# A diffusion backbone layer on eight cores: weight order, row-group fill, scan split and the prompts' gated sums

### Which function is being tuned?

```python
def token_mixer(h, s0_f, s0_b, grid_w, lp):
    z = h @ lp['w_in'] + lp['b_in']
    u_a, u_b, g_a, g_b = split(z)            # 1024, 512, 1024, 1024 columns
    y_f, sf = s5_direction(u_a, s0_f, ..., reverse=False)   # diagonal state-space scan
    y_b, sb = s5_direction(u_a, s0_b, ..., reverse=True)
    v = jax.nn.gelu(y_f + y_b)
    v = v * jax.nn.sigmoid(v @ lp['w_glu'] + lp['b_glu'])
    ya = v @ lp['w_proj_a']
    yb = pool_mix(u_b, lp['w_pool'], lp['pool_scale'], grid_w) @ lp['w_proj_b']
    merged = jax.nn.sigmoid(g_a) * ya + jax.nn.sigmoid(g_b) * yb
    return merged @ lp['w_out'] + lp['b_out'], sf, sb

def trunk_layer(x, mod, s0_f, s0_b, grid_w, lp):             # mod = silu(c) @ w_ada + b_ada
    h = layer_norm(x) * (1.0 + mod[:, 1]) + mod[:, 0]
    tm, sf, sb = token_mixer(h, s0_f, s0_b, grid_w, lp)
    x = layer_norm(DEEPNORM_ALPHA * x + mod[:, 2] * tm, lp['ln1_g'], lp['ln1_b'])
    h2 = layer_norm(x) * (1.0 + mod[:, 4]) + mod[:, 3]
    f = jnp.square(jax.nn.relu(h2 @ lp['w_mlp1'] + lp['b_mlp1'])) @ lp['w_mlp2'] + lp['b_mlp2']
    x = layer_norm(DEEPNORM_ALPHA * x + mod[:, 5] * f, lp['ln2_g'], lp['ln2_b'])
    return x, sf, sb
# D_MODEL 1024, D_FF 4096, 32 prompts of 256 tokens, 8 samples of 1024 tokens; the outputs are
# the prompts' rows, the samples' rows and the prompts' final scan states
```

### What was edited?

- `weight_tiles`: the ada tiles 8 and 9 come after the output weights and no longer between the projection weights; tile 5 comes one group later, tiles 6 and 7 stay in order, one to a group; tile 11 comes after three dense tiles. The products `ada2` and the gate rows follow: gates after pair 8 instead of pair 4.
- GpSimd adds the bias to row tiles 2 to 7 after it has asked for both output tiles (before: between the requests).
- 16 instead of 12 dense products stand between the two row groups.
- The prompts' pairs 0 to 7 carry three scan steps each instead of two, so that 52 instead of 44 steps lie before the output products.
- The sums of gated output and row tile (`xj` + `tmpr`) of the prompts are made by VectorE right after each gated output, and not by GpSimd.

```diff
--- before.py
+++ after.py
@@ -22,17 +22,17 @@
...
 XSEM = tuple(range(8)) + tuple(range(8))
-KEEP_AT = {("glu", 8): (0,), ("glu", 12): (1,), ("proj", 1): (2,), ("proj", 3): (3,), ("proj", 5): (4,), ("proj", 7): (5,), ("proj", 9): (6,),
-           ("proj", 11): (7,), ("proj", 13): (8,), ("proj", 15): (9,), ("J", 0): (10,),
-           **{("w1", 3 * b - 21): (b,) for b in range(11, 29)}, ("w1", 64): (29, 30, 31)}
-
-ADA_AT = ((4, 5), (6,), (7,), (8, 9))
-ADA_P = {1: (0,), 3: (1,), 7: (2,), 11: (3,), 15: (4, 5)}
+KEEP_AT = {("glu", 8): (0,), ("glu", 12): (1,), ("proj", 1): (2,), ("proj", 2): (3,), ("proj", 3): (4,), ("proj", 5): (5,), ("proj", 6): (6,),
+           ("proj", 7): (7,), ("proj", 9): (8,), ("proj", 11): (9,), ("proj", 13): (10,), ("proj", 15): (11,), ("J", 0): (12,),
+           ("w1", 16): (13, 14), **{("w1", 3 * b - 27): (b,) for b in range(15, 31)}, ("w1", 64): (31,)}
+
+ADA_AT = ((4,), (5,), (6,), (7,))
+ADA_P = {3: (0,), 7: (1,), 11: (2,), 15: (3,)}
 S5_PLACE = ("s5", 1)
...
 J_MOD = 10
-W1_FIRST = (12, 16)
+W1_FIRST = (16, 16)
 OWN_PLACE = [(1, "pb", 2)] + [(1, q, 3) for q in ("ga", "pa", "gb", "pb")] + [(1, "out", 0), (1, "out", 1)]
@@ -141,8 +141,10 @@
...
             t += [((1, "ub"), dr.w_ub[0], 4096)]
-            t += [(("ada", w), dr.w_ada[w], 4096) for w in range(10, 12)]
-        t += [((hf, "w1", w), dr.w1[w], 4096) for w in ((4, 5, 6, 0, 1, 2, 3, 7) if hf == 0 else range(8))]
+            t += [(("ada", w), dr.w_ada[w], 4096) for w in range(8, 11)]
+            t += [((0, "w1", w), dr.w1[w], 4096) for w in (4, 5, 6)]
+            t += [(("ada", 11), dr.w_ada[11], 4096)]
+        t += [((hf, "w1", w), dr.w1[w], 4096) for w in ((0, 1, 2, 3, 7) if hf == 0 else range(8))]
         t += [((hf, "w2", w), dr.w2[w], 4096) for w in range(4)]
@@ -179,7 +181,7 @@
...
 
-    first = (range(16, 28), range(16))[hf]
+    first = ([*range(16, 28), *range(4)], range(16))[hf]
     return [(m, th) for th in range(2) for m in first] + [(m, th) for m in range(32) if m not in first for th in range(2)]
@@ -271,18 +273,22 @@
...
                     use("ada2", 0, k, k + 1)
-                if p == 4:
+                if p == 8:
                     use("gt", 0, 0, 1)
...
         if hf == 0:
+            use("ada2", 0, 4, 6)
             use("ub", 1, 0, 8)
-            use("ada2", 0, 6, 8)
         use("J", hf, 0, 8)
...
             pooling(1)
-        use("w1", hf, 0, W1_FIRST[hf])
+            use("ada2", 0, 6, 7)
+        use("w1", hf, 0, 12)
+        if hf == 0:
+            use("ada2", 0, 7, 8)
+        use("w1", hf, 12, W1_FIRST[hf])
         use("J", hf, 8, 16)
@@ -813,7 +819,7 @@
...
             load_v(gb)
-        load_to(tile_no["ada", 5] + 1)
+        load_to(tile_no["ada", 4] + 1)
 
@@ -830,16 +836,14 @@
...
         row = 0
-        for i in range(tile_no["ada", 5] + 1, tile_no[0, "w2", 7] + 1):
+        for i in range(tile_no["ada", 4] + 1, tile_no[0, "w2", 7] + 1):
             load_to(i + 1)
-            for key, steps in (((0, "pb", 3), (9, 10)), (("ada", 8), (11, 12)), ((0, "out", 0), (13, 14)), ((0, "out", 1), (15, 16))):
+            for key, steps in (((0, "pb", 3), (9, 10)), ((0, "out", 1), (12, 13, 13, 14, 15, 16))):
                 if i == tile_no[key]:
...
                         row += 1
-            if i == tile_no["ada", 10]:
-                add_out(0, 0, 8)
             if i == tile_no[0, "w2", 3]:
@@ -1149,9 +1153,9 @@
...
                 e.wait_ge(hs_in, 16)
+                ada2(4)
+                ada2(5)
                 ub(1, hTr[0], 0, 8)
-                ada2(6)
-                ada2(7)
             def w1(lo, hi):
@@ -1164,7 +1168,11 @@
...
                 pooling(1)
-            w1(0, W1_FIRST[hf])
+                ada2(6)
+            w1(0, 12)
+            if hf == 0:
+                ada2(7)
+            w1(12, W1_FIRST[hf])
             transposes("J", hf, 1, xj[hf], (ln_done["J2"], 8 * hf + 8))
@@ -1536,6 +1544,7 @@
...
                 normed_j(7)
+                w1_squared(12, 16)
 
@@ -1563,7 +1572,7 @@
...
                 keep(("proj", p))
-                if hf == 0 and p == 5:
+                if hf == 0 and p == 9:
                     e.wait_ge(*full_at("gt", 0, 0))
@@ -1921,6 +1930,11 @@
...
                     evicted(e.tensor_tensor(out=tr[:, c], in0=b[:], in1=gate1[hf][:, c], op=ALU.mult), "out", hf, 2 * tb + w)
+                if hf == 0:
+                    for w in range(2):
+                        e.wait_ge(*free_at("out", 0, 2 * tb + w))
+                    e.wait_ge(xa1_made, tb + 1)
+                    e.tensor_tensor(out=xj[0][tb][:], in0=xj[0][tb][:], in1=tr[:], op=ALU.add).then_inc(r_made, 1)
 
@@ -1957,6 +1971,11 @@
...
                 scales("J2", 0, 1)
+                ada2(4)
+                ada2(5)
+                for k in range(2, 6):
+                    e.wait_ge(*free_at("ada2", 0, k))
+                e.tensor_scalar(out=mder[:, 1], in0=modT[:, 32:40, :], scalar1=1.0, scalar2=None, op0=ALU.add).then_inc(mod_made, 1)
                 stats2(2)
@@ -1968,14 +1987,12 @@
...
                 ub(1, 6, 8)
-                ada2(6)
-                ada2(7)
-                gates(1)
                 stats1(4)
...
                 pooling(1)
+                ada2(6)
                 stats2(4)
@@ -1992,6 +2009,8 @@
...
                 scales("J2", 0, 7)
+                ada2(7)
+                gates(1)
 
@@ -2021,19 +2040,16 @@
...
                 if hf == 0:
-                    scan_steps(12 + 2 * p, 14 + 2 * p)
+                    scan_steps(12 + 2 * p + min(p, 8), 14 + 2 * p + min(p + 1, 8))
                     for k in ADA_P.get(p, ()):
                         ada2(k)
-                    if p == 3:
+                    if p == 7:
                         gates(0)
...
             if hf == 0:
-                for k in range(2, 6):
-                    e.wait_ge(*free_at("ada2", 0, k))
-                e.tensor_scalar(out=mder[:, 1], in0=modT[:, 32:40, :], scalar1=1.0, scalar2=None, op0=ALU.add).then_inc(mod_made, 1)
                 e.wait_ge(mg_step, 16)
@@ -2046,7 +2062,7 @@
...
             if hf == 0:
-                scan_steps(44, 128)
+                scan_steps(52, 128)
             else:
...
```

### What does the profiler show before the change?

One profiled execution on the slowest core, in us unless ns is written; L12 is line 12 of the kernel. 1 busy time (PEld: TensorE's weight loads), 2 busy tenths in 40 slices (PEclk: granted clock), 3 DMA queues, 4 the chain that ended last, 5 costly groups with the idle time before them and its releaser, 6 DMA issues.

```text
span 1243.9 us, 20825 instructions; the slowest of 8 cores (1219.9 to 1243.9 us)
## 1 busy us (share of the span) xinstructions
PE 1013.9 (82%) x6573; PEld 519.0 (42%) x6666; DVE 760.7 (61%) x1572; ACT 503.4 (40%) x725; POOL 313.7 (25%) x316
## 2 busy tenths in 40 slices
PE   0297577079998969587998979989999798999996
PEld 0254443056444434344443445434443344444442
DVE  7897788923565887777778401566338752462177
ACT  3376686434632211277884101134214475330000
POOL 2486769500011335200005000011054300033000
PEclk9998778579999989698999989989999999999998
DMA  8896738996577675784964396599946416634524
GB/s 210 188 266 166 157 114 151 175 315 190 110 162 141 121 161 147 144 196 85 196 117 147 86 210 152 110 232 198 210 125 115 123 68 179 110 68 119 102 51 85
DMA packets 100059, 186.54 MB, mean 150 GB/s; under 512 B 56752, under 2 KB 64752, under 8 KB 91632
## 3 DMA queue, kind: packets, MB, share of 16 engines
q0 software_dynamic: 15936, 78.42, 36.9%
q1 hardware_dynamic: 67728, 92.94, 26.4%
q10 hardware_dynamic: 16288, 13.83, 3.6%
HBM read 221.38 MB, written 40.08 MB: 210 GB/s over the span
## 4 chain that ended last, share of the span: by engine, by line
PE 43%; DVE 18%; DMA 13%; issue 10%; SPq 10%; ACT 4%; DVEq 1%; ACTq 0%; POOL 0%; POOLq 0%
PE psum L896 18%; SPq L527 10%; PE psum L1195 10%; PE psum L1184 4%; DVE T1S L1874 2%; DVE RS L1878 2%; DVE T1S L1871 2%; PE psum L1108 2%; DMA x1s<-xj 2%; DMA yout<-xf 2%; DVE T2S L1872 2%; DMA Cm<-cmat 2%; DMA u<-uaT 2%; PE psum L890 2%; DMA v<-YgS 1%
## 5 line engine op out<-in xcount | busy, mean ns | idle before, releaser
L896 PE MATMUL psum<-h2T,wring 128*128 128x512 bf16 x1002 | 221.9, 381 | 10.0 <-ACT h2T L1233 9.0
L1195 PE MATMUL psum<-wring,hid 128*128 128x512 bf16 x750 | 169.6, 386 | 7.9 <-ACT hid L1460 3.4
L896 PEld LDWEIGHTS psum<-h2T,wring 128*128 128x128 bf16 x1024 | 100.4, 98 | 130.5 <-issue 11.9
L1195 PEld LDWEIGHTS psum<-wring,hid 128*128 128x128 bf16 x768 | 75.5, 99 | 99.6 <-issue 13.6
L1473 ACT ACTIVATE rl<-psum,bias 128x512 f32<-128x512 f32 x128 | 87.2, 683 | 70.8 <-PE psum L896 65.0
L2073 DVE TENSOR_TENSOR rl<-psum,gate 128x512 f32<-128x512 f32 x32 | 22.1, 690 | 139.9 <-PE psum L1195 129.7
L749 POOL DMA_DIRECT2D wring<-w x32 | 17.1, 536 | 350.9 <-PE psum L896 243.0
L896 PE MATMUL psum<-hTP,wring 128*128 128x512 bf16 x371 | 88.3, 391 | 8.0 <-DMA wring<-w_pb 4.7
L2055 DVE TENSOR_TENSOR hid<-rl 128x512 bf16<-128x512 f32 x48 | 41.8, 883 | 57.2 <-ACT rl L1473 57.2
L1560 ACT ACTIVATE sig<-psum,bias 128x512 f32<-128x512 f32 x32 | 22.0, 687 | 106.2 <-PE psum L896 94.9
L1874 DVE TENSOR_TENSOR T1S<-T1S,T2S 128x128 f32<-128x128 f32 x128 | 55.6, 435 | 13.4
(11 more groups left out here) (240 smaller groups left out, 1959.0 us busy)
## 6 DMA issues: line engine op xcount, KB each, us to landing
wring<-w POOLq DMA_DIRECT2D x32, 1024.0 KB, 10.7
wring<-w_ada POOLq DMA_DIRECT2D x12, 1024.0 KB, 11.1
xsl<-xin SPq DMA_DIRECT2D x16, 512.0 KB, 12.4
xj<-xin SPq DMA_DIRECT2D x128, 64.0 KB, 2.7
x1s<-xj SPq DMA_DIRECT2D x16, 512.0 KB, 3.5
xf<-x1s SPq DMA_DIRECT2D x16, 512.0 KB, 7.5
yout<-xf SPq DMA_DIRECT2D x124, 64.0 KB, 23.6
wy<-WYb ACTq DMA_DIRECT2D x16, 256.0 KB, 4.4
```

The costliest lines, as they stand in the source:

```text
L896: t = e.matmul(b[:], lhsT=wv[:, k, cols], rhs=rhs[:, k, ts], start=(k == 0), stop=(k == nk - 1))
L1195: t = e.matmul(b[:], lhsT=hid[:, 8 * ks + k, tb * 128:(tb + 1) * 128], rhs=wv[:, k, :], start=(ks == 0 and k == 0), stop=(ks == 3 and k == 7))
```

### What were the times without the change?

| | |
|---|---|
| time, median of 3 runs | 1255.05 us (1248.6 to 1264.14) |
| the profiled execution's own time | 1245.01 us |
| span of its slowest core | 1243.9 us (the cores: 1219.9 to 1243.9) |
| TensorE matmuls busy | 1013.9 us, 82% |
| VectorE busy | 760.7 us, 61% |
| ScalarE busy | 503.4 us, 40% |
| GpSimd busy | 313.7 us, 25% |
| prompts' pairs of projections end; output products start, after a load (chain of waits) | 452 us, 465 us |

### What happened to the run time?

New time over old: 0.9944, so faster.

| | before | changed |
|---|---|---|
| median of 16 runs | 1255.36 us | 1246.71 us |
| ratio to before | 1 | 0.9944, 95% interval 0.992 to 0.9968 |
| profiled execution's own time | 1245.01 us | 1243.27 us |
| its slowest core | core 0, 1243.9 us | core 1, 1242.1 us |

The ratio is 7.0 us of 1255.36, interval 4.0 to 10.0: faster, by about half of the 13 us forecast.

What follows compares the result with a forecast made beforehand. The prediction looked to TensorE's waits for output weights and normalised rows between the prompts' gated projections and dense layer; 7 + 6 - 3 + 3 = 13 us off 1255 gave 1242 us, range 1228 to 1257.

Steps and rivals of the forecast that it cites:

- 7 of the 9.3 us for the output weights: Start of the prompts' output products: requesting the second output tile before the bias adds saves 7 of TensorE's 9.3 us wait.
- the late request: Before the output products: the second output tile is asked for only after GpSimd's bias adds for steps 13 and 14.
- 6 us from the fill: Between the prompts' two row groups: four more dense products, 7.0 us of work, fill TensorE's idle time, gaining 6 us.
- 3 us lost by the sums on VectorE: Before the first row group: eight adds on VectorE, 10.2 us, partly offset by fewer GpSimd collisions, net loss 3 us.
- 3 us from the scan steps moved forward: Second product's start: eight scan steps moved into the pairs end the scan sooner, taking out perhaps 3 us.
- The way to the other side: Pairs and first row group: full VectorE stalls TensorE on banks, adds make the group 7 us late; about 1262 us.

### Why was the prediction right in its range and wrong in its terms?

The time, 1246.7 us, lies in the stated range of 1228 to 1257 us, and the forecast, a gain of under 2%, came true. The forecast gain was 13 us and the measured one 7.0 us. The sum was made of four terms, and the term that carries the outcome was not among them, so that the time came out in the range is in part luck.

**The main cause: the second group of pairs no longer waits for its weights.** The 16 pairs of projection products take their weights in four groups. Before, two ada tiles stood in the queue ahead of the second group's weights; the requests waited for room in the ring until 367 us, and TensorE stood idle 1.9 to 4.7 us for the last of them on each of the eight cores, 3.8 to 4.7 us on the four that end last. With one ada tile the requests went out at 349 us and no core waited. First pair to first output product fell from 106.4 to 102.2 us on the mean of the cores. The new order of the weights and of GpSimd's requests alone, without the fill, the scan split and the sums, gave 4.5 us (ratio 0.9964, interval 0.994 to 0.9987), and its pairs took 101.6 us. With ada tile 5 put back into the first group (and tiles 6 and 7 a group sooner) the full change lost 3.8 us again (ratio 0.9974 against 0.9944, overlapping intervals), the wait was back on every core, and its pairs took 107.5 us. The prediction read the pairs' stretch only for VectorE's free time and didn't look for TensorE's waits there, though the chain of waits of the kernel before has an 8 us load of `w_pb` at 368 us.

**"7 of the 9.3 us for the output weights": this term was mis-sized; it is about 1 us.** The prediction had the output products start sooner and counted most of TensorE's wait as saved. The wait went, but what follows is the first group of four row tiles, which VectorE makes, and VectorE had lost less by the wait than TensorE. Before, it made its first gated output 8.9 us after the first output product and then, on the slowest core, stood idle only 5.15 us for the second:

```profile
468.52 0.69 DVE L1923 TENSOR_TENSOR tmpr<-psum,gate 128x512 f32<-128x512 f32 x1 [5.15 <-PE psum L1124]
```

In the changed kernel TensorE doesn't stop, but VectorE gets to its first gated output only after 10.8 us, still busy with the last pairs and scan steps, and then has the sums to make. From there it needed 45 us to the fourth row tile's store. That store was issued 55.8 to 56.1 us after the first output product in the changed kernel, and 53.5 to 56.3 us before. So the first group came 68.0 us after the first output product before and 67.5 us in the changed kernel. TensorE's 9.3 us wait for weights turned into a longer wait for rows, 12.2 to 15.7 us on seven cores. With the new order of weights and requests alone, and no sum on VectorE, it was 67.0 us. The reason given for the late request was wrong as well: the prediction put it down to bias adds that GpSimd made first, but the request waited for a place in the ring, and with the bias adds alone moved behind it, the kernel took as long as before (ratio 1.0002).

What comes last ahead of the first group is, moreover, not VectorE but the store of the fourth row tile beside the dense weights. ScalarE's timeline of core 4 in the changed kernel:

```profile
502.80 1.24 ACT L1234 ACTIVATE xj<-xj,lnsJ 128x1024 f32<-128x1024 f32 x1 [0.70 <-DVE lnsJ L1655]
516.16 1.24 ACT L1234 ACTIVATE xj<-xj,lnsJ 128x1024 f32<-128x1024 f32 x1 [7.46 <-DMA x1s<-xj]
```

and GpSimd's of that core, which asked for two dense tiles and an ada tile just then:

```profile
505.25 0.53 POOL L755 DMA_DIRECT2D wring<-w  x1 [26.77 <-PE psum L1003]
506.11 0.54 POOL L755 DMA_DIRECT2D wring<-w  x1 [0.34 <-issue]
506.64 0.54 POOL L755 DMA_DIRECT2D wring<-w_ada  x1
```

Seven of the eight cores show this wait for the store (6.7 to 10.1 us). On these the dense tile was asked for about 0.5 us ahead of the store, and the store landed 9.6 to 13.0 us after its issue. On core 1 the store went out first, by 0.7 us; it landed in 2.9 us, and the first group came 62.5 us after the first output product, against 67.2 to 70.6 us on the others. Store and dense request of core 1:

```profile
506.54 0.32 SPq L533 DMA_DIRECT2D x1s<-xj  x1
507.25 0.53 POOL L755 DMA_DIRECT2D wring<-w  x1 [27.91 <-PE psum L1003]
```

This points to the weights slowing the store, and the DMA's share of 1.03 from 512 to 524 us on core 4 fits. No run was made with their order changed, and core 1 didn't end sooner for it (1242.1 us, the slowest).

**"6 us from the fill": this step failed; it gave nothing.** The fill is the four more dense products between the two row groups, 7 us of work put where TensorE had waited. With 12 products between the groups instead of 16 the changed kernel took the same time (ratio 0.9945 against 0.9944), and the stretch from the first group to the second dense product was 2.1 us shorter, 141.1 against 143.2 us (1.5 us on the cores with equal clocks). There are three reasons. First, little was left to fill: with 12 products TensorE waited 3.1 us ahead of the second group on each core, not the 7.5 us of the kernel before. Second, ScalarE squares the extra products before it modulates the second group's rows. It began to modulate 1.6 to 4.7 us after the transposes began (1.2 us before), so transposes to next dense product took 8.1 us on the mean of the cores, and 7.4 us with 12 products. ScalarE's timeline of core 1, where the transposes began at 557.87 us:

```profile
560.29 0.63 ACT L1468 ACTIVATE hid<-rl 128x512 bf16<-128x512 f32 x1
560.83 5.45 ACT L1241 ACTIVATE h2T<-psum,modT,mder 128x512 bf16<-128x512 f32 x8
```

TensorE then waits 3.6 to 4.9 us for them, 1.5 to 2.2 us before. Third, the products behind that wait run in part at the lower of TensorE's two clocks. Core 5 of the changed kernel stood idle 3.56 us, and this is the stretch after it:

```profile
560.00:566.00 6.00, 6.00 (x23) 2.44 (x22) 4.58 (x18) 3.44 (x5) 0.00 (x0) 0.76 0.69 194
566.00:572.00 6.00, 6.00 (x29) 2.74 (x28) 4.58 (x18) 5.33 (x9) 0.53 (x1) 1.00 1.04 404
```

The granted clock was 0.76 there, a stretch partly at 1.2 and partly at 2.4 GHz, and 23 matmuls were made in the time of 29. The Trainium skill, TensorE: Matmul & The Clock Gate, section "What's actually happening", says that the clock is halved by a gate that follows how busy the array has been; the trace agrees here, 0.76 behind the idle time and 1.00 after it. Idle time is not the only thing that lowers it: cores 0 to 3 of this execution show 0.94 from 580 to 645 us, with TensorE busy throughout. Before, the idle time came ahead of the transposes, and these ran slow (5.70 us on core 5 instead of 3.66). That had cost little, as ScalarE's modulation ends what follows: transposes to next dense product took 7.5 us then and 7.3 us now on that core. Now the idle time comes ahead of the dense products.

ScalarE may hold up the stage's end too, but this isn't shown by a run of its own. Copies of scan states are placed six products sooner in this stage, and ScalarE waits for VectorE to make them: on core 5 seven waits, 7.0 us in sum. The second dense product waits for ScalarE 3.2 to 6.5 us over the eight cores instead of 3.4, most on core 5:

```profile
ACT ZS L1223 <- DVE RS L1887: 7.0, 7, 1.3
PE psum L1203 <- ACT hid L1468: 6.5, 1, 6.5
```

**"3 us lost by the sums on VectorE": right in direction, a third of the size.** Giving the sums back to GpSimd brought the first group 0.8 us sooner (1.5 us if core 1 with its quick store is left out) and left the time where it was (ratio 0.9932, interval 0.9895 to 0.997). Eight sums took 1.23 us each, 9.8 us, and collisions with GpSimd's sums, up to 1.9 us each, went. The Trainium skill, SBUF — State Buffer, section "SBUF: two separate sides", describes these as an exclusive lock between VectorE operations with two inputs in SBUF and GpSimd operations that read it. The rows agree: 3.17 us against 1.28 for the affine operation, while evictions out of PSUM kept their 0.69 us.

**"3 us from the scan steps moved forward": of the right size, as far as the runs can tell.** With 44 steps ahead the changed kernel took 0.9967 of the time before, with 52 0.9944, and TensorE waited 2.1 to 3.0 us again ahead of the sample's first state-space output. The two intervals overlap. With the new weight order, both kernels with 44 steps took 154.7 and 156.0 us from the second dense product to the sample's gates and the four with 52 steps 150.9 to 151.5. The kernel before took 151.1 with 44 steps, although it waits for the first state-space output too, 0.7 to 3.9 us. Its profiled execution was lucky in another wait of that stage, that for the stores of the sample's outputs: 5.1 us on the mean of the cores, against 7.0 to 9.0 us in the seven other kernels, among them the one with only the bias adds moved (7.6 us; its stage took 153.1 us).

**The way to the other side didn't occur.** The prediction's worst case was that three scan steps a pair fill VectorE so that TensorE stalls, and that the sums make the first group 7 us late. TensorE was busy 25.00 of 25 us in the pairs, and the first group came no later.

In sum, the weights' order measured alone gave 4.5 us, and the fill, the sums and the scan together 2.5 us more, a difference within the two intervals. Of the three, the scan is the only one whose removal made the kernel slower.

### What carries over to other kernels?

A wait of TensorE is worth its length only if the engines that follow it have nothing of their own to finish meanwhile; follow the next stage's own chain (here VectorE's 45 us and a store) from its start to its end before counting the wait. In a ring of weights, look at what each request waited for: here a tile needed late, placed ahead of tiles needed soon, cost more than the late request that the change was named for. Work put into a gap must also be paid by the engine that finishes it, and a short wait just ahead of long products costs clock as well as time.

### What did the runs show of the hardware?

In every profiled execution one core of each pair of neighbours (0 and 1, 2 and 3, and so on) was behind, by 8.8 us or more. Before, the spans were 1243.9 and 1229.2, 1219.9 and 1241.9, 1223.8 and 1243.8, 1221.7 and 1243.2 us; in the changed kernel the slower ones were 1, 2, 4 and 6. Part of that is there before the output products, which began between 440.4 and 450.5 us in the changed kernel. Part comes in the stage with the sample's outputs: cores 1, 2, 4 and 6 waited 11.3 to 13.2 us for their stores there, the others 4.2 to 5.6 us. The metric is thus that of the late core of a pair, and a gain on the others doesn't count.

On the late cores, what the pairs gained is partly hidden in the two profiled executions: their pairs fell from 107.2 to 107.9 us to 101.9 to 102.3 us, while second dense product to the sample's gates rose from 153.0 to 154.8 us to 157.0 to 158.4 us. It rose with the wait for the stores, here on the slowest core, first before, then changed:

```profile
PE psum L981 <- ACT YgS L1312: 6.2, 1, 6.2
...
PE psum L985 <- ACT YgS L1320: 13.2, 1, 13.2
```

The same wait reached 13.8 us in the kernel with only the bias adds moved, so it isn't a mark of the change; what sets it is open.
